# Order of row turning, read-out and weight splits in the experts of a one-core backbone step

## The chip, the cores and the metric

One Trainium2 chip, one core of it. The metric is the device time of one execution in microseconds (us), the median of several runs; smaller is better. Times inside the profile count from the start of the profiled execution's span.

## The reference

One inference step of a hybrid backbone: 128 context tokens and 1024 latent tokens, model width 1024. After a mixer (pooling, neighbourhood attention, DeltaNet) each token goes to a mixture of 16 experts with 2 chosen per token. Only that last part is touched here:

```python
hid = jax.nn.silu(jnp.einsum('td,edf->tef', t, w_gate)) * jnp.einsum('td,edf->tef', t, w_up)
hid = hid * gates.astype(hid.dtype)[..., None]
return jnp.einsum('tef,efd->td', hid, w_down).reshape(b, l, d)
```

with 1024 x 512 weights `w_gate` and `w_up` and a 512 x 1024 weight `w_down` for each expert, all in f32.

## The kernel before

The kernel runs in stages, one after the other with a barrier between them. `stage_experts` takes the 16 experts in an order found by the router: at even places p stands an expert with two blocks of 128 rows, at odd places one with a single block. So there are 24 row blocks. One pass of the loop over p is called step p here.

**Three products for one.** Each f32 operand is cut into a rounded part ("high") and what is left of it ("low"), and a product is made of three matmuls (`three`, L2019 to L2021): high x high, high x low, low x high. Both weights and rows are cut in this way.

**Weight units.** Each expert has six units of 128 x 2048 words: both halves of gate, up and down. SyncE loads unit j into one of seven buffers (L1805) once TensorE is through with unit j - 7. `split(j)` is two instructions: ScalarE casts the unit to its high part (L1873), then VectorE subtracts to get the low part (L1951). A matmul group waits for `low_done` of its unit.

**Rows.** GpSimd gathers a block (L1861) into one of two buffers. `turn_rows` on TensorE transposes it with 8 matmuls (L2032) into PSUM; `rows_out` reads it out as two ScalarE casts (L1878) and two VectorE subtractions (L1957).

**TensorE's order in step p**, one queue: gate half 0 of p, turn the hidden rows of p-1 (L2062), up half 0 of p, down of p-1, turn block 0 of p+1, gate half 1 of p, turn block 1 of p+1 (only where p+1 is even), up half 1 of p. For an expert with two blocks, half 0 of gate takes block 1 first and block 0 second. Before it overwrites the PSUM bank of a block, gate half 0 waits for the product of the expert before it (`hid_done`):

```python
before = first_block(p - 1) if blocks_at(p) == 1 or b == 0 else first_block(p - 2) + 1
pe.wait_ge(hid_done, before + 1)
```

So at an even place block 1 has no such wait that still matters, but block 0 waits for the product of the odd expert p-1; at an odd place the one block waits for the product of block 0 of the even expert p-1.

**The order of ScalarE and VectorE in step p**, written out by hand and the same on both, each an in-order queue. Call the six splits of a step s0 to s5 (in the code `split(J + AHEAD)` to `split(J + AHEAD + 5)`): s0 and s1 are half 1 of gate and up of p, s2 and s3 half 0 of gate and up of p+1, s4 and s5 the two halves of down of p. From step 1 on:

- silu (ScalarE L1888) and product (VectorE L1965, sets `hid_done`) of expert p-1, in the code `gate_out`
- s0
- read-out of the turned hidden rows of p-1 (`hid_out`, L1895 and L1970)
- s1, s2
- copy of the result of p-1 (`y_out`, ScalarE L1902, VectorE L1978), and its store, issued on ScalarE's queue (L1906)
- read-out of block 0 of p+1
- s3, s4
- read-out of block 1 of p+1, if there is one
- s5

`turn_rows` waits for the copy of a result, `y_act` and `y_dve` of the same block number of expert p-1 when it turns rows of p+1.

Of the kernel before, what the change touches and what calls it, by code (L numbers as in the profile page):

```python
# [28 lines left out]
N_EXP, GRP, TOP = 16, 4, 2  # L29
# [1753 lines left out]
def blocks_at(p):  # L1783


    return 2 if p % 2 == 0 else 1


def first_block(p):
    return 3 * (p // 2) + 2 * (p % 2)  # L1790
# [18 lines left out]
def stage_experts(nc, s, d):  # L1809
# [10 lines left out]
    AHEAD = 4  # L1820
# [24 lines left out]
    with nc.Block() as block:  # L1845
# [19 lines left out]
        @block.scalar  # L1865
        def _(act):
            def split(j):
                if j >= N_UNITS:
                    return
                act.wait_ge(s.unit_in[j % UNIT_X], 16 * (j // UNIT_X + 1))  # L1870
                if j >= UNIT_H:
                    multiplied(act, j - UNIT_H)
                nc.scalar.copy(s.unit_high[j % UNIT_H], s.unit_x[j % UNIT_X]).then_inc(high_done, 1)  # L1873

            def rows_out(p, b):
                act.wait_ge(turned, first_block(p) + b + 1)
                for h in range(2):
                    nc.scalar.copy(s.hgT_high[p % 2][:, 4 * h:4 * h + 4, b * P:(b + 1) * P],  # L1878
                                   s.bank[rows_bank(p, b) + h].rearrange("p (a b) -> p a b", a=4)).then_inc(rows_high, 1)

            def gate_out(p, b):
                if b == blocks_at(p) - 1:
                    multiplied(act, at(p, "w_up", 1))
                else:
                    act.wait_ge(first_up, p // 2 + 1)
                if first_block(p) + b >= 2:
                    act.wait_ge(hid_done, first_block(p) + b - 1)
                nc.scalar.activation(s.gate_silu[(first_block(p) + b) % 2], s.bank[2 * b], ACT.Silu).then_inc(silu_done, 1)  # L1888

            def hid_out(p, b):  # L1890
                v = first_block(p) + b
                act.wait_ge(hid_turned, v + 1)
                if v >= 2:
                    act.wait_ge(down_done, v - 1)
                nc.scalar.copy(s.hidT_high[v % 2], s.bank[4 + 2 * b].rearrange("p (a b) -> p a b", a=FB)).then_inc(hid_high, 1)  # L1895

            def y_out(p, b):
                v = first_block(p) + b
                act.wait_ge(down_done, v + 1)
                if v >= 3:  # L1900
                    act.wait_ge(y_stored[v % 3], 16 * (v // 3))
                nc.scalar.copy(s.y_rows[v % 3][:, 0:512], s.bank[4 + 2 * b]).then_inc(y_act, 1)  # L1902

                act.wait_ge(y_act, v + 1)
                act.wait_ge(y_dve, v + 1)
                act.dma_start(d["slot_rows"][v * P:(v + 1) * P, :], s.y_rows[v % 3]).then_inc(y_stored[v % 3], 16)  # L1906

            rows_out(0, 0)
            split(0)
            rows_out(0, 1)  # L1910
            for j in range(1, AHEAD):
                split(j)
            for p in range(N_EXP + 1):
                J = at(p, "w_gate", 0) if p < N_EXP else at(p - 1, "w_down", 0)
                if p >= 1:
                    for b in range(blocks_at(p - 1)):
                        gate_out(p - 1, b)
                if p < N_EXP:
                    split(J + AHEAD)
                if p >= 1:  # L1920
                    for b in range(blocks_at(p - 1)):
                        hid_out(p - 1, b)
                if p == N_EXP:
                    for b in range(blocks_at(p - 1)):
                        y_out(p - 1, b)
                    continue
                split(J + AHEAD + 1)
                if p >= 1:
                    split(J + AHEAD + 2)
                    for b in range(blocks_at(p - 1)):  # L1930
                        y_out(p - 1, b)
                if p + 1 < N_EXP:
                    rows_out(p + 1, 0)
                if p >= 1:
                    split(J + AHEAD + 3)
                    split(J + AHEAD + 4)
                else:
                    split(J + AHEAD + 2)
                if p + 1 < N_EXP and blocks_at(p + 1) == 2:
                    rows_out(p + 1, 1)  # L1940
                split(J + AHEAD + (5 if p >= 1 else 3))
            for i in range(3):
                act.wait_ge(y_stored[i], 16 * len(range(i, BLOCKS, 3)))

        @block.vector
        def _(dve):
            def split(j):
                if j >= N_UNITS:
                    return
                dve.wait_ge(high_done, j + 1)  # L1950
                nc.vector.tensor_tensor(s.unit_low[j % UNIT_X], s.unit_x[j % UNIT_X], s.unit_high[j % UNIT_H].bitcast(F32), ALU.subtract).then_inc(low_done, 1)  # L1951

            def rows_out(p, b):
                for h in range(2):
                    dve.wait_ge(rows_high, 2 * (first_block(p) + b) + h + 1)
                    part = (slice(None), slice(4 * h, 4 * h + 4), slice(b * P, (b + 1) * P))
                    nc.vector.tensor_tensor(s.hgT_low[p % 2][part], s.bank[rows_bank(p, b) + h].rearrange("p (a b) -> p a b", a=4),  # L1957
                                            s.hgT_high[p % 2][part].bitcast(F32), ALU.subtract).then_inc(rows_low, 1)

            def gate_out(p, b):  # L1960
                v = first_block(p) + b
                dve.wait_ge(silu_done, v + 1)
                if v >= 2:
                    dve.wait_ge(hid_turned, v - 1)
                nc.vector.tensor_tensor(s.hid_rows[v % 2], s.gate_silu[v % 2], s.bank[2 * b + 1], ALU.mult).then_inc(hid_done, 1)  # L1965

            def hid_out(p, b):
                v = first_block(p) + b
                dve.wait_ge(hid_high, v + 1)
                nc.vector.tensor_tensor(s.hidT_low[v % 2], s.bank[4 + 2 * b].rearrange("p (a b) -> p a b", a=FB),  # L1970
                                        s.hidT_high[v % 2].bitcast(F32), ALU.subtract).then_inc(hid_low, 1)

            def y_out(p, b):
                v = first_block(p) + b
                dve.wait_ge(down_done, v + 1)
                if v >= 3:
                    dve.wait_ge(y_stored[v % 3], 16 * (v // 3))
                nc.vector.tensor_copy(s.y_rows[v % 3][:, 512:1024], s.bank[5 + 2 * b]).then_inc(y_dve, 1)  # L1978

            rows_out(0, 0)  # L1980
            split(0)
            rows_out(0, 1)
            for j in range(1, AHEAD):
                split(j)
            for p in range(N_EXP + 1):
                J = at(p, "w_gate", 0) if p < N_EXP else at(p - 1, "w_down", 0)
                if p >= 1:
                    for b in range(blocks_at(p - 1)):
                        gate_out(p - 1, b)
                if p < N_EXP:  # L1990
                    split(J + AHEAD)
                if p >= 1:
                    for b in range(blocks_at(p - 1)):
                        hid_out(p - 1, b)
                if p == N_EXP:
                    for b in range(blocks_at(p - 1)):
                        y_out(p - 1, b)
                    continue
                split(J + AHEAD + 1)
                if p >= 1:  # L2000
                    split(J + AHEAD + 2)
                    for b in range(blocks_at(p - 1)):
                        y_out(p - 1, b)
                if p + 1 < N_EXP:
                    rows_out(p + 1, 0)
                if p >= 1:
                    split(J + AHEAD + 3)
                    split(J + AHEAD + 4)
                else:
                    split(J + AHEAD + 2)  # L2010
                if p + 1 < N_EXP and blocks_at(p + 1) == 2:
                    rows_out(p + 1, 1)
                split(J + AHEAD + (5 if p >= 1 else 3))

        @block.tensor
        def _(pe):
# [64 lines left out]
            for p in range(N_EXP):  # L2081
# [4 lines left out]
                if p >= 1:  # L2086
                    down(p - 1)
                if p + 1 < N_EXP:
                    turn_rows(p + 1, 0)
                gate_or_up(p, "w_gate", 1)  # L2090
                if p + 1 < N_EXP and blocks_at(p + 1) == 2:
                    turn_rows(p + 1, 1)
                gate_or_up(p, "w_up", 1)
            turn_hid(N_EXP - 1)
            down(N_EXP - 1)
# [255 lines left out]
```

## Time and profile before

| | us |
|---|---|
| median of 3 runs (2133.76 to 2137.94) | 2137.88 |
| the profiled execution | 2132.23 |
| its span | 2130.3 |
| experts, first turning to last result copy (1585.7 to 2059.5) | 474 |
| two steps, an odd and an even one, in the middle of the experts | 57.3 |

One line of a timeline is: start in us, duration in us, engine, line of the kernel, operation, output <- inputs, shapes, count, and in brackets how long the engine was idle before it and what released it. PE is TensorE's matmul, ACT ScalarE, DVE VectorE. Matmuls overlap, so the start of the next one, not the duration, gives the pace. A line with x2 or x3 holds that many instructions one behind the other.

### The profile page before, as it was taken

How to read it: one execution, taken by the hardware profiler on the slowest of the kernel's cores; microseconds unless marked ns; L12 is line 12 of the kernel's file. 1: busy time of each engine (PE TensorE's matmuls, PEld its weight loads, DVE VectorE, ACT ScalarE, POOL GpSimd, SP SyncE). 2: the span in 40 equal slices, each digit the busy share in tenths (PEclk: the TensorE clock that was granted, in tenths of full speed). 3: DMA queues.
4: the chain of work that ended last, by engine and by line, in shares of the span. 5: the costliest groups of instructions: out<-in, count | busy, mean ns of one | idle time of the engine just before them, and what ended most of it. 6: DMA issues, size and time to landing. Idle time of an engine off the chain costs nothing. (4 is left out here: it accounts for less than half of the span.)

```text
span 2130.3 us, 26521 instructions
## 1 busy us (share of the span) xinstructions
PE 1769.8 (83%) x10778; PEld 1417.3 (67%) x10778; DVE 1074.6 (50%) x1679; ACT 669.4 (31%) x1020; POOL 203.6 (10%) x212
## 2 busy tenths in 40 slices
PE   5299999779999888898799988799719999999960
PEld 1299999657777627787688887455317787777740
DVE  0411441436555435766655666343626666666626
ACT  2411211434434512222222222211115544554521
POOL 0400000011012000300400000000030000000012
PEclk9599999879999998789798899899759999999985
DMA  9420010121014140000000000422466777877736
GB/s 280 32 80 20 21 60 26 26 58 18 10 18 148 54 147 25 4 1 1 1 1 1 1 1 1 172 69 69 151 126 231 257 265 275 287 277 269 258 124 236
DMA packets 131501, 218.32 MB, mean 102 GB/s; under 512 B 48401, under 2 KB 59665, under 8 KB 131249
## 3 DMA queue, kind: packets, MB, share of 16 engines
q1 hardware_dynamic: 119283, 174.65, 27.0%
q0 software_dynamic: 8640, 29.37, 3.7%
q10 hardware_dynamic: 3456, 12.58, 1.4%
q8 instruction: 88, 1.44, 0.3%
q14 instruction: 34, 0.28, 0.0%
HBM read 186.51 MB, written 31.06 MB: 102 GB/s over the span
## 5 line engine op out<-in xcount | busy, mean ns | idle before, releaser
L1951 DVE TENSOR_TENSOR unit_low<-arena,unit_high 128x2048 fp32r<-128x2048 f32 x96 | 216.3, 2288 | 45.5 <-ACT unit_high L1873 45.5
L1873 ACT CAST unit_high<-arena 128x2048 fp32r<-128x2048 f32 x96 | 179.8, 1919 | 20.6 <-DMA arena<-in_w_gate 19.9
L606 PE MATMUL psum<-w_high,hT_high 128*128 128x256 f32 (+3 forms) x504 | 142.5, 283 | 11.7 <-DVE w_low L563 11.7
L606 PE MATMUL psum<-w_high,hT_low 128*128 128x256 f32 (+3 forms) x504 | 143.0, 284 | 0.0
L606 PE MATMUL psum<-w_low,hT_high 128*128 128x256 f32 (+3 forms) x504 | 142.7, 283 | 0.0
L1474 PE MATMUL psum<-arena 128*128 128x512 f32 x288 | 127.6, 595 | 4.4 <-DMA arena<-in_w_out 2.7
L2019 PE MATMUL psum<-unit_high,hgT_high_big 128*128 128x512 f32 x256 | 105.5, 412 | 24.3 <-DVE hgT_low_big L1957 24.3
L892 PE MATMUL psum<-arena 128*64 128x128 f32 (+1 forms) x848 | 119.3, 284 | 4.6 <-ACT arena L776 4.5
L1180 ACT COPY arena<-psum 128x512 f32<-128x512 f32 x108 | 63.2, 586 | 185.8 <-PE psum L1312 185.8
L570 DVE COPY arena<-psum 128x256 f32<-128x256 f32 (+5 forms) x47 | 20.1, 435 | 200.0 <-PE psum L606 115.2
L892 PEld LDWEIGHTS psum<-arena 128*64 128x64 f32 (+1 forms) x848 | 91.0, 138 | 42.7 <-issue 33.1
L782 ACT ACTIVATE arena<-arena 128x768 f32<-128x768 f32 (+2 forms) x72 | 64.8, 900 | 147.6 <-DVE arena L834 142.8
L1331 PE MATMUL psum<-arena 128*128 128x128 f32 x720 | 97.8, 283 | 14.8 <-DVE arena L1232 14.8
L606 PEld LDWEIGHTS psum<-w_high,hT_high 128*128 128x128 f32 x504 | 95.5, 190 | 12.1 <-DVE w_low L563 12.1
L2020 PE MATMUL psum<-unit_low,hgT_high_big 128*128 128x512 f32 x256 | 102.5, 400 | 0.0
L1331 PEld LDWEIGHTS psum<-arena 128*128 128x128 f32 x720 | 88.2, 194 | 21.4 <-issue 16.2
L2021 PE MATMUL psum<-unit_high,hgT_low_big 128*128 128x512 f32 x256 | 102.3, 400 | 0.0
L1323 PE MATMUL psum<-arena 128*128 128x128 f32 x720 | 100.8, 286 | 0.0
L1474 PEld LDWEIGHTS psum<-arena 128*128 128x128 f32 x288 | 53.2, 190 | 66.9 <-issue 63.3
L606 PEld LDWEIGHTS psum<-w_high,hT_low 128*128 128x128 f32 x504 | 95.5, 189 | 0.0
L606 PEld LDWEIGHTS psum<-w_low,hT_high 128*128 128x128 f32 x504 | 95.4, 189 | 0.0
L1323 PEld LDWEIGHTS psum<-arena 128*128 128x128 f32 x720 | 93.4, 203 | 0.0
(300 smaller groups left out, 3912.3 us busy)
## 6 DMA issues: line engine op xcount, KB each, us to landing
arena<-in_w_gate SPq DMA_DIRECT2D x32, 1024.0 KB, 10.5
arena<-in_w_up SPq DMA_DIRECT2D x32, 1024.0 KB, 6.4
arena<-in_w_down SPq DMA_DIRECT2D x32, 1024.0 KB, 5.7
arena<-in_w_ada SPq DMA_DIRECT2D x12, 2048.0 KB, 8.8
slot_rows<-arena ACTq DMA_DIRECT2D x24, 512.0 KB, 7.8
arena<-in_x_sample SPq DMA_DIRECT2D x16, 512.0 KB, 12.0
w_whole<-in_w_in SPq DMA_DIRECT2D x8, 1024.0 KB, 5.3
slot_rows<-arena POOLq DMA_DIRECT2D x14, 512.0 KB, 8.8
```

The lines of the kernel that those rows point to most:

```text
L606: mm = nc.tensor.matmul(out_of(i), tile_of_third(h[a], t0 // P)[:, k], w[b][:, k, :], start=first, stop=last)
L782: nc.scalar.activation(w, w, ACT.Exp, scale=-1.0, bias=s.at_nm[:, u % 4:u % 4 + 1], accum_out=s.at_sum[:, u % 4:u % 4 + 1]).then_inc(weigh ...
L892: mm = nc.tensor.matmul(s.bank[6 + u % 2][half, 0:P], v, s.wT[u % 2][0:n, b * P:(b + 1) * P], start=(b == 0), stop=(b == len(every) - 1))
L1180: nc.scalar.copy(s.Z[r], s.bank[4 * r + 3]).then_inc(z_ready[r], 1)
L1323: mm = nc.tensor.matmul(b[0][:, cols], s.LT[r][:, cols], s.X[r][:, cols], start=True, stop=True)
L1331: mm = nc.tensor.matmul(b[1][:, cols], s.Z[r][:, cols], s.Y[r][:, cols], start=True, stop=True)
L1474: mm = nc.tensor.matmul(s.bank[2 * (t % 2) + half], mix[k][:, t * P:(t + 1) * P], s.w_out[:, k, half * 512:(half + 1) * 512], start=(k == ...
L1873: nc.scalar.copy(s.unit_high[j % UNIT_H], s.unit_x[j % UNIT_X]).then_inc(high_done, 1)
L1951: nc.vector.tensor_tensor(s.unit_low[j % UNIT_X], s.unit_x[j % UNIT_X], s.unit_high[j % UNIT_H].bitcast(F32), ALU.subtract).then_inc(low_d ...
L2019: nc.tensor.matmul(out, w[0], x[0], start=first, stop=False)
L2020: nc.tensor.matmul(out, w[0], x[1], start=False, stop=False)
L2021: return nc.tensor.matmul(out, w[1], x[0], start=False, stop=last)
```

## The change

On all three engines both blocks of p+1 now come one behind the other. TensorE turns block 1 directly behind block 0, ahead of gate half 1 of p. On ScalarE and VectorE the read-out of both blocks stands directly behind the copy of the result, and s2, s3, s4 and s5 all follow behind it: s2 has moved from ahead of the result copy, s3 and s4 from ahead of the read-out of block 1. ScalarE and VectorE get the same edit.

```diff
                 split(J + AHEAD + 1)
                 if p >= 1:
-                    split(J + AHEAD + 2)
                     for b in range(blocks_at(p - 1)):
                         y_out(p - 1, b)
                 if p + 1 < N_EXP:
-                    rows_out(p + 1, 0)
-                if p >= 1:
-                    split(J + AHEAD + 3)
-                    split(J + AHEAD + 4)
-                else:
-                    split(J + AHEAD + 2)
-                if p + 1 < N_EXP and blocks_at(p + 1) == 2:
-                    rows_out(p + 1, 1)
-                split(J + AHEAD + (5 if p >= 1 else 3))
+                    for b in range(blocks_at(p + 1)):
+                        rows_out(p + 1, b)
+                for i in range(2, 6 if p >= 1 else 4):
+                    split(J + AHEAD + i)
...
                 if p + 1 < N_EXP:
-                    turn_rows(p + 1, 0)
+                    for b in range(blocks_at(p + 1)):
+                        turn_rows(p + 1, b)
                 gate_or_up(p, "w_gate", 1)
-                if p + 1 < N_EXP and blocks_at(p + 1) == 2:
-                    turn_rows(p + 1, 1)
                 gate_or_up(p, "w_up", 1)
```

## Rows read from the trace of the kernel before

**Rows 1.** The page, part 1: busy time, share of the span, instructions.
```profile
PE 1769.8 (83%) x10778; PEld 1417.3 (67%) x10778; DVE 1074.6 (50%) x1679; ACT 669.4 (31%) x1020; POOL 203.6 (10%) x212
```
**Rows 2.** Waits of PE in the experts: total us, times, longest.
```profile
PE psum L2019 <- DVE hgT_low_big L1957: 24.3, 8, 4.7
PE psum L2032 <- DVE arena L1978: 6.1, 7, 0.9
```
**Rows 3.** Timeline of PE, an odd step going over into an even one.
```profile
1694.42 1.04 PE L2032 MATMUL psum<-arena 128*128 128x128 f32 x8
1695.22 0.47 PE L2019 MATMUL psum<-unit_high,hgT_high_small 128*128 128x512 f32 x1
...
1698.07 1.03 PE L2032 MATMUL psum<-arena 128*128 128x128 f32 x8
...
1701.45 0.39 PE L2021 MATMUL psum<-unit_high,hgT_low_small 128*128 128x512 f32 x1
1704.66 0.47 PE L2019 MATMUL psum<-unit_high,hgT_high_big 128*128 128x512 f32 x1 [2.82 <-DVE hgT_low_big L1957]
...
1707.50 0.39 PE L2019 MATMUL psum<-unit_high,hgT_high_big 128*128 128x512 f32 x1
```
**Rows 4.** Timeline of ACT, same stretch.
```profile
1695.79 1.07 ACT L1878 CAST hgT_high_big<-psum 128x512 fp32r<-128x512 f32 x2 [0.58 <-PE psum L2032]
1696.74 3.74 ACT L1873 CAST unit_high<-arena 128x2048 fp32r<-128x2048 f32 x2
...
1701.31 1.95 ACT L1873 CAST unit_high<-arena 128x2048 fp32r<-128x2048 f32 x1
```
**Rows 5.** Timeline of DVE, same stretch.
```profile
1694.63 0.69 DVE L1978 COPY arena<-psum 128x512 f32<-128x512 f32 x1 [4.76 <-PE psum L2021]
1696.41 1.29 DVE L1957 TENSOR_TENSOR hgT_low_big<-psum,hgT_high_big 128x512 fp32r<-128x512 f32 x2 [1.09 <-ACT hgT_high_big L1878]
1698.71 4.50 DVE L1951 TENSOR_TENSOR unit_low<-arena,unit_high 128x2048 fp32r<-128x2048 f32 x2 [1.01 <-ACT unit_high L1873]
1703.12 1.28 DVE L1957 TENSOR_TENSOR hgT_low_big<-psum,hgT_high_big 128x512 fp32r<-128x512 f32 x2
1704.32 2.28 DVE L1951 TENSOR_TENSOR unit_low<-arena,unit_high 128x2048 fp32r<-128x2048 f32 x1
1706.52 0.68 DVE L1965 TENSOR_TENSOR arena<-arena,psum 128x512 f32<-128x512 f32 x1
```
**Rows 6.** Timeline of PE, an even step going over into an odd one.
```profile
1722.64 1.07 PE L2032 MATMUL psum<-arena 128*128 128x128 f32 x8 [0.88 <-DVE arena L1978]
...
1734.47 0.39 PE L2019 MATMUL psum<-unit_high,hgT_high_small 128*128 128x512 f32 x1
```
**Rows 7.** Timeline of DVE, the stretch of rows 6.
```profile
1721.80 0.69 DVE L1978 COPY arena<-psum 128x512 f32<-128x512 f32 x1 [3.99 <-PE psum L2021]
...
1726.65 6.70 DVE L1951 TENSOR_TENSOR unit_low<-arena,unit_high 128x2048 fp32r<-128x2048 f32 x3 [1.00 <-ACT unit_high L1873]
1733.27 0.68 DVE L1965 TENSOR_TENSOR arena<-arena,psum 128x512 f32<-128x512 f32 x1
```
**Rows 8.** Stretches behind a stall of PE: length, busy per engine, granted clock (PEclk), DMA.
```profile
1594.20:1597.40 3.20, 3.18 (x8) 2.52 (x9) 3.20 (x2) 3.20 (x3) 0.00 (x0) 0.50 0.01 5
1646.10:1648.70 2.60, 2.60 (x6) 2.11 (x7) 2.53 (x2) 1.12 (x1) 0.00 (x0) 0.50 1.05 415
1704.70:1707.30 2.60, 2.60 (x12) 2.10 (x12) 2.50 (x2) 1.16 (x1) 0.00 (x0) 1.00 1.04 414
...
1993.90:1996.50 2.60, 2.60 (x7) 2.02 (x8) 2.43 (x2) 1.47 (x1) 0.00 (x0) 0.50 1.05 403
1722.70:1725.30 2.60, 2.60 (x16) 2.30 (x17) 0.94 (x2) 1.55 (x3) 0.94 (x1) 1.00 0.87 244
```
**Rows 9.** Timeline of DVE, the last step (p = 15).
```profile
2045.68 2.29 DVE L1951 TENSOR_TENSOR unit_low<-arena,unit_high 128x2048 fp32r<-128x2048 f32 x1 [2.46 <-ACT unit_high L1873]
2048.59 0.69 DVE L1965 TENSOR_TENSOR arena<-arena,psum 128x512 f32<-128x512 f32 x1 [0.62 <-ACT arena L1888]
```

More of the change, by code:

```diff
@@ L2000, in _ @@
                 if p >= 1:
-                    split(J + AHEAD + 2)
                     for b in range(blocks_at(p - 1)):
@@ L2004, in _ @@
                 if p + 1 < N_EXP:
[L2005 to L2010, printed above, removed]
-                if p + 1 < N_EXP and blocks_at(p + 1) == 2:
-                    rows_out(p + 1, 1)
-                split(J + AHEAD + (5 if p >= 1 else 3))
+                    for b in range(blocks_at(p + 1)):
+                        rows_out(p + 1, b)
+                for i in range(2, 6 if p >= 1 else 4):
+                    split(J + AHEAD + i)
         @block.tensor
@@ L2088, in _ @@
                 if p + 1 < N_EXP:
-                    turn_rows(p + 1, 0)
+                    for b in range(blocks_at(p + 1)):
+                        turn_rows(p + 1, b)
                 gate_or_up(p, "w_gate", 1)
-                if p + 1 < N_EXP and blocks_at(p + 1) == 2:
-                    turn_rows(p + 1, 1)
                 gate_or_up(p, "w_up", 1)
```

## The prediction

> **What bounds the kernel now.** The page's first part comes first: TensorE (PE) is busy for 83% of the span, VectorE (DVE) for half of it and ScalarE (ACT) for a third [rows 1]. So the next question is where TensorE stands still in the experts, and the waits by pair of lines answer it [rows 2]: 24.3 us in 8 waits for the low part of a block of rows, and 6.1 us in 7 waits for the copy of a result. The first of the 8 is the start of the stage, 4.7 us, which the change leaves alone (step 0 has one following block, and its order stays as it was). The other seven are (24.3 - 4.7) / 7 = 2.8 us each, one at every passage from an odd step into an even one (p = 1, 3, .. 13).
>
> The timelines of one such passage show why. TensorE finishes up half 1 of the odd expert at about 1701.68 (last matmul 1701.45, pace 0.23) and starts the next gate only at 1704.66 [rows 3]. It waits for block 1, turned at 1698.07, but VectorE takes up its read-out only at 1703.12, behind two weight splits begun at 1698.71 [rows 5]. That is the stall the change aims at. The reader should look two lines further: behind that read-out come one more split (s5, 1704.32) and then the product L1965, from 1706.52 to 1707.20 [rows 5]. TensorE's gate takes block 1 first, twelve matmuls, and reaches block 0 at 1707.50 [rows 3]; block 0 waits for exactly this product. It shows no wait today because it is 0.3 us ahead. VectorE's whole chain, from the result copy to the product, is therefore as long as TensorE's path with its stall in it.
>
> **The change part by part.** I take VectorE's queue from the result copy on, with the durations of the rows, and ask when each thing for which TensorE waits is there.
>
> *Odd step into an even one, turning.* Block 0 is turned as now, 1694.42 to 1695.22 [rows 3]. Block 1 now follows at once, and must wait for the copy of the second result block, which ends on VectorE at 1695.32 [rows 5]. A turning starts 0.15 us after such a copy (1721.80 + 0.69 = 1722.49, start 1722.64) [rows 6, 7]: 1695.47, a new stall of 0.25, with gate and up half 1 queued behind it. The turning's own 0.80 us only moves. TensorE is through with up half 1 at 1701.68 + 0.25 = 1701.93.
>
> *Read-outs.* ScalarE casts block 0 at 1695.79 as now [rows 4], block 1 1.05 later (1695.47 instead of 1694.42), at 1696.84. VectorE's subtractions follow; block 1 is complete near 1699.0, 3 us before TensorE asks for it. The old stall's cause is gone.
>
> *Splits.* The next ScalarE instruction starts 0.95 after a pair of casts began (1695.79 to 1696.74), so s2 is cast at 1697.79, and VectorE starts a split 1.97 after ScalarE did (1696.74 to 1698.71) [rows 4, 5]: s2 at 1699.76, ended at 1702.05. TensorE gets going 0.26 after the end of what it waited for (1703.12 + 1.28 = 1704.40, start 1704.66) [rows 3, 5]: gate of block 1 begins at 1702.31, a stall of 0.4 in place of 2.8. Its twelve matmuls take 2.84, to 1705.15.
>
> *The product.* But now four splits instead of three stand between the result copy and the product. s2 has left a place where VectorE had time (it is idle for 4.76 us ahead of that result copy [rows 5]) for one where it has none. Splits follow one another at 2.21 us (three from 1726.65 to 1733.27 [rows 7]), so the product starts at 1699.76 + 4 x 2.21 = 1708.60 and ends at 1709.28, with 0.15 for the release 1709.43. Block 0 began at 1707.50; it now begins **1.93 us later**, after a stall of 4.3 us. ScalarE does not hold this up: its casts follow at 1.83, s5 at 1703.3, later than the 1701.31 at which it ran without waiting for its load [rows 4].
>
> *Even step into an odd one* (p = 2, 4, .. 14). No second block, but s2 is moved here too. VectorE has three splits from 1726.65 and the product from 1733.27 to 1733.95; TensorE starts the next gate at 1734.47, 0.5 behind it [rows 6, 7]. With s2 first of four the product starts at 1726.65 + 8.83 = 1735.48, ends at 1736.16, and TensorE starts at 1736.31: **1.84 us later**, a stall where there was none.
>
> *Last step.* Two splits follow the last result copy instead of one: the second starts 2.21 after 2045.68 and ends at 2050.1, so the product starts near 2050.1 instead of 2048.59 [rows 9]: 1.5 us.
>
> *At no price.* The result copies themselves don't come sooner: both engines were idle ahead of them (4.76 and 3.99 us [rows 5, 7]). s3 to s5 move past the second read-out, but what needs them (up half 0, then down) comes over 3 us of matmuls later. Splits issue no DMA; SyncE's loads follow TensorE's progress and shift with it. GpSimd's gather is released by the turning, so it starts some 2.6 us sooner in seven passages and meets the loads there (the DMA share stands at 1.04 in that stretch [rows 8]). A load of s5 that lands late would cost nothing up to 1704.4, since VectorE takes s5 only at 1706.4; beyond that it costs what it is late.
>
> *The clock.* After the 2.8 us stalls the granted clock was 0.50, so 1.2 GHz, in four of the seven (the first and the last of them stand in rows 8) and 1.00, 2.4 GHz, in three: 6 matmuls in 2.60 us against 12 [rows 8], so 6 x 0.22 = 1.3 us each. After the 0.88 us stalls it stayed at 1.00, after the 4.7 us one it was 0.50 [rows 8]. In the four slow passages block 0 was itself 1.3 later, and the change costs 1.93 - 1.3 = 0.63 there. After the new 4.3 us stalls, nearest to 4.7, I take the low clock seven times, 9.1 us (bounds: four times, 5.2, and seven times 1.6, as the eight slow matmuls at 1594 would give, 11). After the new 1.84 us stalls, half way between none of seven and four of seven, I take two, 2.6 us (bounds 0 and 9.1).
>
> *Sum.* Odd into even 3 x 1.93 + 4 x 0.63 = 8.3; even into odd 7 x 1.84 = 12.9; end 1.5; together 22.7. Clock 9.1 + 2.6 = 11.7. In all **+34.4 us**. On the profiled execution (2132.2, its span and 1.9 around it) this gives 2166.6, on the median, which lies 5.7 above it, 2172.3. I forecast **2172**.
>
> The Trainium skill, TensorE: Matmul & The Clock Gate, section HAM oscillation, describes a stream of matmuls that stops for a wait in every tile and starts each tile on the slow clock again. [...] The trace agrees only in part: four of seven at 2.8 us, none at 0.88.
>
> **The rivals.**
> 1. *Every stall falls to the low clock*, the short ones too: +40.9, 2179. For it: 2.8 us was enough four times. Against it: the three times it wasn't, and 1.84 is shorter. [...]
> 2. *Only the passages into even steps pay.* If the product at an even place had more room than the 0.5 us I read, the 12.9 and 2.6 drop out: 8.3 + 9.1 + 1.5 = +18.9, 2157. Against it: three splits run there without a pause up to the product [rows 7].
> 3. *Faster: the stall goes and nothing takes its place.* This holds if the product is there when block 1's twelve matmuls end, at 1705.15: VectorE would need to be 4.3 us, two splits, sooner than I make it. Then each of seven passages gains 2.82 - 0.25 - 0.38 = 2.19, 15.3 us, and four times 1.3 of clock, 5.2: -20.5, 2117. Against it: the queue's order leaves no split behind the product.
> 4. *s5's load lands late*, pushed by the earlier gather: 2 us in seven passages, +14 on top, 2186. Against it: 1.1 us of room beyond the casts' own pace.
> 5. *The parts cancel*: the slow passages gain, the fast ones lose, and even steps keep their room; within 0.2%.
>
> **How the numbers follow.** Forecast 0.60, rivals 1 to 5: 0.18, 0.10, 0.05, 0.04, 0.03. About 0.2% is what a measurement can tell from no change. Faster is rival 3, same rival 5, slower the rest: 0.05, 0.03, 0.92. The forecast's own low end is 2132.2 + 22.7 + 5.2 - 2.1 (the release of 0.15 taken as nothing in 14 passages) = 2158.0; rival 2, made on the profiled execution (2132.2 + 18.9 = 2151.1) and on the median (2157), takes it to 2154, halfway. The high end is 2137.9 + 22.7 + 11 + 9.1 = 2180.7, with releases of 0.26 for 0.15 another 1.5: 2182. Rivals 3 to 5 stay outside, 0.12.
>
> **What would show it.** In the profile after: the 2.8 us waits of L2019 on hgT_low gone; in their place seven waits of L2019 on the product L1965 of about 4.3 us in the middle of gate half 0 (from block 1's to block 0's matmuls) and seven of about 1.8 at its start; some 0.4 on L1951, 0.25 on L1978; four splits in a row on VectorE (about 8.9 us) ahead of L1965; two steps taking 61 to 64 us for 57.3. The forecast is wrong if no L2019 wait names L1965, or if those waits are shorter than 2.8 in the even steps.

## The result

| | before | after |
|---|---|---|
| median us, 4 runs each | 2137.91 | 2172.33 |
| lowest to highest | 2133.76 to 2139.82 | 2170.16 to 2176.31 |
| profiled execution | 2132.23 | 2176.31 |
| experts, first turning to the last matmul's end | 473.1 | 512.6 |

The changed kernel takes 1.0166 times as long (95% interval 1.0144 to 1.0187), 34.4 us more on the medians. In the profiled executions the experts' stage alone grew by 39.5 us; another 4.2 us of the difference between the two profiles lie ahead of that stage, where nothing was changed (first turning at 1585.67 before, 1589.87 after). The profiled execution after is the slowest of its four, that of before is faster than all four of its own, so the two profiles stand further apart (44.1) than the medians.

The waits of PE in the experts, after (total us, times, longest), the answer to [rows 2]:

```profile
PE psum L2007 <- DVE arena L1959: 41.6, 14, 4.3
PE psum L2020 <- DVE arena L1972: 6.1, 7, 0.9
PE psum L2007 <- DVE hgT_low_big L1951: 4.6, 1, 4.6
PE psum L2050 <- DVE arena L1959: 2.9, 1, 2.9
```

VectorE's lines have moved up by 6 and TensorE's by 12: L2007 to L2009 are the three matmuls, L1945 the split on VectorE, L1951 the rows' low part, L1959 the product, L1972 the result copy, L2020 the turning of rows, L2050 that of the hidden rows. Of the eight waits for a block's low part only the start of the stage is left. In their place stand 14 waits for the product, a line that doesn't occur in [rows 2] at all.

Timeline of PE, an odd step going over into an even one, then the start of the next odd expert; it answers to [rows 3] and [rows 6]:

```profile
1704.81 2.10 PE L2020 MATMUL psum<-arena 128*128 128x128 f32 x16
1706.66 0.48 PE L2007 MATMUL psum<-unit_high,hgT_high_small 128*128 128x512 f32 x1
...
1711.99 0.39 PE L2009 MATMUL psum<-unit_high,hgT_low_small 128*128 128x512 f32 x1
1712.40 0.50 PE L2007 MATMUL psum<-unit_high,hgT_high_big 128*128 128x512 f32 x1
...
1715.03 0.39 PE L2009 MATMUL psum<-unit_high,hgT_low_big 128*128 128x512 f32 x1
1719.70 0.65 PE L2007 MATMUL psum<-unit_high,hgT_high_big 128*128 128x512 f32 x1 [4.28 <-DVE arena L1959]
...
1748.09 0.39 PE L2009 MATMUL psum<-unit_high,hgT_low_big 128*128 128x512 f32 x1
1750.16 0.47 PE L2007 MATMUL psum<-unit_high,hgT_high_small 128*128 128x512 f32 x1 [1.68 <-DVE arena L1959]
```

Gate of block 1 starts 0.41 us behind the last matmul of the odd expert: the 2.8 us are gone. Its twelve matmuls end, and then TensorE stands 4.28 us in the middle of the gate half. At the next passage it stands 1.68 us at the start.

DVE over the same stretches, the answer to [rows 5] and [rows 7]:

```profile
1705.01 0.69 DVE L1972 COPY arena<-psum 128x512 f32<-128x512 f32 x1 [4.75 <-PE psum L2009]
1706.79 2.48 DVE L1951 TENSOR_TENSOR hgT_low_big<-psum,hgT_high_big 128x512 fp32r<-128x512 f32 x4 [1.09 <-ACT hgT_high_big L1878]
1710.06 8.89 DVE L1945 TENSOR_TENSOR unit_low<-arena,unit_high 128x2048 fp32r<-128x2048 f32 x4 [0.79 <-ACT unit_high L1873]
1718.87 0.68 DVE L1959 TENSOR_TENSOR arena<-arena,psum 128x512 f32<-128x512 f32 x1
...
1735.67 0.69 DVE L1972 COPY arena<-psum 128x512 f32<-128x512 f32 x1 [6.19 <-PE psum L2009]
...
1740.52 8.90 DVE L1945 TENSOR_TENSOR unit_low<-arena,unit_high 128x2048 fp32r<-128x2048 f32 x4 [1.01 <-ACT unit_high L1873]
1749.33 1.28 DVE L1959 TENSOR_TENSOR arena<-arena,psum 128x512 f32<-128x512 f32 x2
```

Both read-outs are done at 1709.27, early, as wanted. Then come four splits without a pause, 8.89 us, and only then the product. From the start of the result copy to the first gate matmul of block 0 it is 1719.70 - 1705.01 = 14.69 us, where it was 12.87 [rows 3, 5]; at the other passage 1750.16 - 1735.67 = 14.49, where it was 12.67 [rows 6, 7]. Both have grown by 1.82.

The stretches behind the stalls (length, busy of PE, PEld, DVE, ACT, POOL, granted clock, DMA), the answer to [rows 8]; three behind the 4.3 us stalls, two behind the 1.7 us ones:

```profile
1655.90:1658.50 2.60, 2.60 (x6) 2.05 (x7) 1.99 (x1) 0.00 (x0) 0.00 (x0) 0.50 0.90 332
1719.80:1722.40 2.60, 2.60 (x7) 2.02 (x8) 2.00 (x1) 0.00 (x0) 0.00 (x0) 0.50 0.92 337
2035.30:2037.90 2.60, 2.60 (x7) 2.02 (x8) 1.94 (x1) 0.00 (x0) 0.00 (x0) 0.50 0.44 159
1687.50:1690.10 2.60, 2.60 (x12) 2.12 (x13) 2.26 (x2) 0.73 (x1) 0.00 (x0) 1.00 0.96 332
1750.20:1752.80 2.60, 2.60 (x12) 2.16 (x13) 2.27 (x2) 0.71 (x1) 0.00 (x0) 1.00 0.86 321
```

All seven stretches behind the long stalls are at 0.50, all seven behind the short ones at 1.00.

### The profile page after: what moved, and what is told of

Read it like the earlier page. It is cut to its first block and busy times, and to the rows that moved or that the text cites. A ratio compares the mean times of both kernels' runs of the same rounds, so it can differ in the third digit from the quotient of the medians.

```text
span 2174.5 us, 26521 instructions
## 1 busy us (share of the span) xinstructions
PE 1788.1 (82%) x10778; PEld 1427.8 (66%) x10778; DVE 1074.8 (49%) x1679; ACT 669.0 (31%) x1020; POOL 194.6 (9%) x212
## 5 line engine op out<-in xcount | busy, mean ns | idle before, releaser
L1945 DVE TENSOR_TENSOR unit_low<-arena,unit_high 128x2048 fp32r<-128x2048 f32 x96 | 215.7, 2288 | 35.8 <-ACT unit_high L1873 35.7
L606 PE MATMUL psum<-w_high,hT_high 128*128 128x256 f32 (+3 forms) x504 | 143.0, 284 | 11.7 <-DVE w_low L563 11.7
L2007 PE MATMUL psum<-unit_high,hgT_high_big 128*128 128x512 f32 x256 | 109.9, 429 | 34.7 <-DVE arena L1959 29.9
L2009 PE MATMUL psum<-unit_high,hgT_low_big 128*128 128x512 f32 x256 | 106.1, 415 | 0.0
```

The costliest lines, as they stand in the source:

```text
L606: mm = nc.tensor.matmul(out_of(i), tile_of_third(h[a], t0 // P)[:, k], w[b][:, k, :], start=first, stop=last)
L2007: nc.tensor.matmul(out, w[0], x[0], start=first, stop=False)
L2009: return nc.tensor.matmul(out, w[1], x[0], start=False, stop=last)
```

## The experiments

Theory A is that of the prediction: the number of splits between result copy and product on VectorE sets the end of each passage. Its rivals: the early turning and read-out cost something themselves (B); the slow clock is most of it. Each ratio is to the kernel before as measured beside the experiment, 2139.88 us in the median for 1, 2, 3 and 5 and 2139.15 for 4, 6, 7 and 8. Stages are those of the profiled executions. Where a diff changes the order of splits, ScalarE and VectorE get the same edit, shown once.

**1. s2 back ahead of the copy**, the rest of the change kept:

```diff
                 if p >= 1:
+                    split(J + AHEAD + 2)
                     for b in range(blocks_at(p - 1)):
                         y_out(p - 1, b)
...
-                for i in range(2, 6 if p >= 1 else 4):
+                for i in range(3, 6) if p >= 1 else range(2, 4):
```

> The changed kernel, with one split per step, s2, put back ahead of the result copy on ScalarE and VectorE; the early turning and read-out of both blocks stay. Theory A (the number of splits between the result copy and the product on VectorE sets the end of a passage): three splits again. Odd step into even one: product ends about 12.4 us after the start of the result copy, block 0's gate starts about 0.3 us sooner than in the kernel before, after a wait of L2007 on L1959 of some 2.4 us in the middle of the gate half; even step into odd one: no wait on the product. Time 2131 to 2142, about that of the kernel before: the stall has moved, not gone. Theory B (the early turning and read-out are what costs): stays within 5 us of 2172.

Measured: 2137.91 us, 0.9992 of the kernel before (0.9977 to 1.0007); stage 472.6. The wait of PE on the product (L2009 is the matmul here, L1960 the product):

```profile
PE psum L2009 <- DVE arena L1960: 16.8, 7, 2.4
```

Timeline of DVE, an odd step going over into an even one (L1946 is the split):

```profile
1697.87 0.69 DVE L1973 COPY arena<-psum 128x512 f32<-128x512 f32 x1 [4.75 <-PE psum L2011]
1699.65 2.48 DVE L1952 TENSOR_TENSOR hgT_low_big<-psum,hgT_high_big 128x512 fp32r<-128x512 f32 x4 [1.09 <-ACT hgT_high_big L1878]
1702.92 6.69 DVE L1946 TENSOR_TENSOR unit_low<-arena,unit_high 128x2048 fp32r<-128x2048 f32 x3 [0.79 <-ACT unit_high L1873]
1709.54 0.68 DVE L1960 TENSOR_TENSOR arena<-arena,psum 128x512 f32<-128x512 f32 x1
```

The product ends 12.35 us after the copy's start. So the whole loss goes with one split, B falls, and the early turning and read-out by themselves bring next to nothing: a stall of 2.4 us on the product stands where 2.8 us on the rows stood, and two steps at the high clock take 56.95 us where they took 57.26. This is the hidden half of the kernel before: the stall that its profile names had a second one right behind it.

**2. s2 moved alone**, in the kernel before: turning and read-outs stay.

```diff
-                    split(J + AHEAD + 2)
                     for b in range(blocks_at(p - 1)):
                         y_out(p - 1, b)
                 if p + 1 < N_EXP:
                     rows_out(p + 1, 0)
                 if p >= 1:
+                    split(J + AHEAD + 2)
                     split(J + AHEAD + 3)
```

> The kernel before, with one edit: s2 moves from ahead of the result copy to behind the first read-out on ScalarE and VectorE. Turning and the read-out of block 1 stay where they were. Theory A: four splits between result copy and product. Odd into even: the wait on block 1's low part grows from 2.8 to 5.0 us, the clock falls behind it every time; even into odd: a wait on the product of 1.7 to 1.8 us. Sum 7 x 2.2 + 7 x 1.8 + 1.5 and 7 x 1.7 less 4 x 1.3 of clock, about +36: 2174 (2165 to 2180). Theory B: no rows are moved, so about 2138.

Measured: 2177.37 us, 1.0176 (1.0147 to 1.0206); stage 513.6. The waits of PE (lines as in the kernel before):

```profile
PE psum L2019 <- DVE hgT_low_big L1957: 39.8, 8, 5.0
PE psum L2019 <- DVE arena L1965: 11.7, 7, 1.7
```

As A has it, with no row moved: the whole loss without the part of the change that was meant to help. In odd steps s2 stands ahead of block 1's read-out here, so TensorE waits for the rows, 5.0 us, and not for the product.

**3. Two splits instead of three**: the first experiment's kernel, and in odd steps s5 behind the product.

```diff
                         gate_out(p - 1, b)
+                if p >= 2 and p % 2 == 0:
+                    split(at(p - 1, "w_gate", 0) + AHEAD + 5)
                 if p < N_EXP:
                     split(J + AHEAD)
...
-                for i in range(3, 6) if p >= 1 else range(2, 4):
+                for i in range(3, 5 if p % 2 else 6) if p >= 1 else range(2, 4):
```

> The first experiment's kernel (s2 ahead of the result copy, both blocks turned and read out early), and besides, in odd steps only, s5 moves behind the product of the expert (into the next step, behind silu and product). Theory A: two splits stand between result copy and product in an odd step, product ends about 10.2 us after the start of the result copy; block 0's gate then waits 0.3 us or nothing. Each of seven passages gains 2.5 us on the kernel before and four of them 1.3 of clock: about -23, 2115 (2110 to 2122), faster than both. Theory B: over 2150. A theory C, that s5 is missed by down of the same expert, would show as waits of L2007 on L1945 or on the hidden rows' low part and eat 1 to 3 us per passage of the gain.

Measured: **2113.42 us**, 0.9873 (0.9843 to 0.9902), faster than both; stage 450.6, 22.5 less than before. The wait of PE on the product (L2013 the matmul, L1962 the product):

```profile
PE psum L2013 <- DVE arena L1962: 1.3, 7, 0.2
```

Timeline of DVE, an odd step going over into an even one (L1948 is the split):

```profile
1701.49 4.49 DVE L1948 TENSOR_TENSOR unit_low<-arena,unit_high 128x2048 fp32r<-128x2048 f32 x2 [0.79 <-ACT unit_high L1873]
1705.90 0.68 DVE L1962 TENSOR_TENSOR arena<-arena,psum 128x512 f32<-128x512 f32 x1
1706.50 2.28 DVE L1948 TENSOR_TENSOR unit_low<-arena,unit_high 128x2048 fp32r<-128x2048 f32 x1
```

Four, three and two splits give stalls on the product of 4.3, 2.4 and 0.2 us. Down doesn't miss s5 (no wait names it). Only with the product brought forward does the early read-out pay.

**4. TensorE's part alone**: block 1 turned early in the kernel before, ScalarE and VectorE as they were (the last hunk of the change).

> The kernel before, with TensorE's part of the change alone: block 1 is turned directly behind block 0; ScalarE and VectorE keep their old order. Theory A: block 1 is read out when VectorE comes to it, not when it is turned, so gate half 0 starts at the same time; TensorE stands 0.25 us in front of the second turning and about 2.55 instead of 2.8 us in front of the gate, on hgT_low as before. Time that of the kernel before, within 3 us (2135 to 2141). Theory B (the early turning itself costs or brings something): over 2145, or under 2130.

Measured: 2134.59 us, 0.9979 (0.9959 to 0.9998); stage 474.6 against 473.1. The wait of PE on the rows:

```profile
PE psum L2019 <- DVE hgT_low_big L1957: 23.1, 8, 4.5
```

Seven waits of (23.1 - 4.5) / 7 = 2.66, a little over the 2.55 expected. The time lies 0.4 us under the range that I gave; the stage shows no gain, and the interval reaches to 0.02% of no change. The executions of this kernel had a mean granted clock of 0.8975 in the median, those of before beside it 0.895; whether the turning has a part in that no run shows.

**5. The clock by itself**: the changed kernel, with TensorE kept at work during the 4.3 us.

```diff
+                    if half == 0 and kind == "w_gate" and p >= 2 and blocks_at(p) == 2 and b == 0:
+                        for _ in range(36):
+                            nc.tensor.transpose(s.bank[5][:, 0:P], s.ident, s.ident)
                     if half == 0 and p >= 1:
```

> The changed kernel with 36 more transposes of the identity into a free PSUM bank, on TensorE at even places between the gate matmuls of block 1 and of block 0, where it waits 4.3 us for the product. They take 3.6 to 4.0 us at the high clock, so they end ahead of the product, and nothing else changes. If the clock falls because TensorE stands still, the stretch behind the stall is at 1.00 instead of 0.50 and the seven passages give back what the slow matmuls cost, 6 to 12 matmuls x 0.2 us each, about 14 us in all: 2158 (2154 to 2163). If the clock falls anyway, or costs nothing, 2172 or a little more.

Measured: 2160.76 us, 1.0099 (1.0074 to 1.0124); stage 496.5, 16.1 less than after. The stretch behind a filled stall, columns as above:

```profile
1718.90:1721.50 2.60, 2.60 (x12) 2.10 (x13) 2.11 (x1) 0.00 (x0) 0.00 (x0) 1.00 0.93 343
```

The clock stays at 1.00. So some 16 us of the stage after are slow matmuls behind the stalls. The kernel before had paid about 5.6 us of the kind (four falls at 1.4), so of the 39.5 us that the stage grew the clock is some 11: the rival that it is most of them falls.

**6. The two kinds of passage apart**: s2 back in even steps only.

```diff
+                    if p % 2 == 0:
+                        split(J + AHEAD + 2)
                     for b in range(blocks_at(p - 1)):
                         y_out(p - 1, b)
```

(and the loop over the later splits starts at 3 there).

> The changed kernel, with s2 back ahead of the result copy in the even steps only (the passages from an even step into an odd one). Theory A: the seven waits of 1.7 us on the product at the start of the odd experts' gate go, and with them 7 x 1.8 = 12.7 us; the seven waits of 4.3 us and the slow matmuls behind them stay: 2159 to 2160 (2155 to 2164). If the two kinds of passage were not independent (one pays for the other), it would stay at 2172 or fall to 2138.

Measured: 2160.37 us, 1.0096 (1.0064 to 1.0129); stage 500.1, 12.5 less than after. The 1.7 us waits are gone, the long ones stay (L2011 the matmul, L1961 the product):

```profile
PE psum L2011 <- DVE arena L1961: 29.9, 7, 4.3
```

On the medians 12 us less than after, as expected for the one kind; the two are independent.

**7. One wait further**: the third experiment, without the wait on the result copy at the turning of odd experts, and s3 ahead of the copy in even steps.

```diff
-                if p >= 2:
+                if p >= 2 and blocks_at(p) == 2:
                     u = first_block(p - 2) + b
...
+                    if p % 2 == 0:
+                        split(J + AHEAD + 3)
                     for b in range(blocks_at(p - 1)):
```

(and in even steps the loop over the later splits starts at 4).

> The third experiment's kernel (s2 ahead of the copy, s5 behind the product in odd steps), and besides the turning of an odd expert's rows no longer waits for the result copy of the expert two before, whose banks it doesn't use, and in even steps s3 is also ahead of the copy, so that the product comes a split sooner. Theory A: the seven waits of 0.88 us go and nothing follows: 6 us less than the third experiment, 2107 (2103 to 2111). If the product or a split is late in its place, the gain is under 3 us.

Measured: 2108.07 us, 0.9842 (0.9809 to 0.9875); stage 442.2, 8.4 less than in the third. The seven waits of 0.88 us are gone and nothing has taken their place (the largest sum of waits of PE left behind the stage's start is 1.5 us). Of the 8.4 us, 7.5 are the seven double steps, 53.70 us each against 54.77, of which the wait is 0.88; most of the rest is the end of the stage, which stayed at the high clock here.

**8. The clock in the kernel before**: 24 transposes in its 2.8 us stall.

```diff
+                    if half == 0 and kind == "w_gate" and p >= 2 and blocks_at(p) == 2 and b == 1:
+                        pe.wait_ge(rows_low, 2 * v)
+                        for _ in range(24):
+                            nc.tensor.transpose(s.bank[5][:, 0:P], s.ident, s.ident)
```

> The kernel before, with 24 more transposes of the identity into a free PSUM bank where TensorE waits 2.8 us for block 1 of an even expert; they take about 2.4 us. The clock then stays at 1.00 behind all seven stalls; in the profiled execution it fell behind four of them, at 1.3 us each: 5 us less, 2132 (2129 to 2136). If the clock fell anyway, 2138.

Measured: 2126.26 us, 0.9932 (0.9903 to 0.9960); stage 466.7, 6.4 less than in the profile of before. The stretch behind a filled stall:

```profile
1706.50:1709.10 2.60, 2.60 (x12) 2.08 (x12) 2.60 (x2) 0.93 (x1) 0.00 (x0) 1.00 1.04 413
```

The time lies 2.7 us under the range that I gave. The profiled executions, 2132.23 and 2126.26, agree with the 5 us expected; the medians show 13. The one profiled execution of before lies 5.7 us under its median. That the others lose the clock more often, the record gives no sign of: the mean granted clock is 0.895 in the profiled execution and 0.895 in the median of the 14 beside this experiment. Why they are slower stays open.

## Why the prediction was right, and where a term was off

It said 2172, and 2172.33 came. The mechanism was right; that the time came within 0.4 us is luck. The clock term was 5 us too small, and the medians moved 5 us less than the stages of the two profiles.

- **What bounds the kernel.** Right: the visible stall hid a second chain of the same length. Experiment 1 is the proof, the stall goes and the time doesn't.
- **Turning and read-outs.** Right, and a little cheaper: gate of block 1 waits 0.2 us for its split (0.41 from start to start, of which 0.23 is the pace) where I had 0.4. The 0.25 us in front of the second turning came as forecast: from the first of the 16 transposes to the next matmul it is 1706.66 - 1704.81 = 1.85 us, where two turnings of 0.80 [rows 3] need 1.60. The early turning alone brought the stage nothing (experiment 4).
- **The product, odd into even.** 1.93 forecast, 1.82 measured; stall 4.3 forecast, 4.28 measured. Most of the 0.1 is the first of the four splits, which starts 1710.06 - 1705.01 = 5.05 us behind the start of the result copy, where I had 5.13.
- **Even into odd.** 1.84 forecast, 1.82 measured; experiment 6 gives the seven back for 12 us of the 12.9 forecast.
- **Last step.** 1.5 forecast; the wait there went from 1.4 to 2.9.
- **The clock** is the term that was mis-sized. From turning to turning of an odd expert, two steps took 57.26 us in the kernel before where the clock held and 58.67 where it fell (1665.38, 1722.64 [rows 6], 1781.31), so 1.4 each, where I had 1.3. After, the pairs take 63.7 and 62.7 in turn (1736.50 to 1800.24 to 1862.94): less 57.26 and 2 x 1.82, the slow stretch costs 1.8 three times and 2.8 four times, 16.6 together. I had 9.1, with 11 as the upper end. The stalls fell to the low clock seven times out of seven, as forecast, but stayed there for 7 or 8 matmuls in three and 12 in four, where the stalls of before had 6 or 7. What sets this number no run shows. For the short stalls I had two of seven, 2.6 us; it was none. All together, 16.6 against 11.7; experiment 5 gives back 16.1.
- **The clock, how often.** The row from which I took seven times out of seven was weak: behind the 4.7 us stall the clock was low [rows 8], but TensorE had stood for 38.5 us ahead of the stage, and the clock was at 0.50 before that stall too (1585.6 to 1588.0). Experiments 2 and 6, with the low clock behind all seven of their long stalls, bear it out.
- **The sum in the stage.** 7 x 2 x 1.82 + 16.6 - 4 x 1.4 + 1.5 = 38.0 of the 39.5 us; the stage's start adds 0.8, with 12 slow matmuls behind its first stall for 8. That the medians grew by 34.4 and not by 39 is in part the choice of the profiled executions. That of after has the lowest mean granted clock of its four, 0.888 against 0.890 to 0.894, and is the longest. That of before has 0.895, as have 8 of the 27 executions measured beside the experiments, and those took 2137 to 2144 us; why it is the faster one stays open.
- **Rivals.** All stalls to the low clock (1), 22.7 and 14 falls at 1.3: wrong for the short ones. Only one kind of passage pays (2): wrong, 14 waits. Faster (3): this is what experiment 3 makes, at the price I named, two splits; it came out at 2113 for 2117. A late load of s5 (4): no wait names it. The parts cancel (5): no.

The Trainium skill (TensorE: Matmul & The Clock Gate, HAM oscillation) describes a kernel whose wait in every tile is long enough to bring the slow clock back; it doesn't say this of every wait. The trace agrees for the 4.3 us stalls, seven of seven, and shows none of it for the 1.7 us ones. Of the seven stalls of 2.4 us in experiment 1 the clock fell behind four and held behind three, so no one length parts the two here.

## What to carry to other kernels

Ahead of removing the longest stall, ask what the same engine waits for a few instructions later, and when that is there: here it was 0.3 us ahead, and that was all the gain (experiment 1). On in-order queues count the work between two events that another engine waits for; an instruction moved out of idle time into that stretch costs at each pass its length less the slack that stood there, 1.8 us here for a split of 2.21, and one moved out of it gave 2.2 back (experiment 3). The order that worked puts what is due first: read-out, the two splits that are due, the product, and what is due late behind it.

## What the runs showed of the hardware

Whether the clock falls behind a stall of TensorE went with the stall's length, more regularly than I had taken it: none of seven behind 0.88 us, none behind 1.7 (three kernels, seven each), four of seven behind 2.4 (experiment 1) and 2.7 to 2.8 (before, experiment 4), all behind 4.3 (after, experiment 6) and 5.0 (experiment 2). Length alone doesn't tell it: at the end of the stage two stalls of 1.41 and 1.49 us, with 0.66 us of transposes between them, had the low clock behind them in five of six kernels (before and experiments 1, 3, 4 and 8; not 7). What a fall then costs varied between 1.8 and 2.8 us behind stalls of one length (after). Transposes of the identity into a free bank kept the clock at 1.00 in all 14 filled stalls and showed no delay (two steps took 57.2 us in experiment 8, as before where the clock held): 16 us of the stage after, 6 of the stage before.
